# A two-layer block: the SSD scan's products as hi and lo columns, and its modulation sums moved into the first layer

**Profiler page.** The page is one execution under the profiler, slowest core; times in us unless marked ns, Lnnn a source line. Parts: engine busy times, 40 slices in busy tenths (PEclk is TensorE's granted clock), DMA queues, the critical chain, the costliest instruction groups (busy, mean ns, idle before and its releaser), DMA issues.

```text
span 1637.4 us, 19978 instructions
## 1 busy us (share of the span) xinstructions
PE 1608.3 (98%) x7698; PEld 1315.5 (80%) x7698; DVE 699.7 (43%) x870; ACT 533.6 (33%) x774; POOL 500.9 (31%) x442
## 2 busy tenths in 40 slices
PE   7999999999999999999999999999999999999998
PEld 7878888888888888888886665788888888888886
DVE  4342544447543333322545654554435543333223
ACT  4322332223532222312444453322225422222121
POOL 2870001310288000185102685187001871000000
PEclk9999999999999999999999999999999999999999
DMA  6533122222454334243221232154322453332331
GB/s 195 169 114 102 52 78 53 77 77 82 150 154 140 91 102 115 94 156 135 79 89 52 65 111 83 52 159 130 97 100 77 133 152 102 102 90 89 103 116 51
DMA packets 189293, 170.86 MB, mean 104 GB/s; under 512 B 20656, under 2 KB 161968, under 8 KB 189232
## 3 DMA queue, kind: packets, MB, share of 16 engines
q1 hardware_dynamic: 181168, 144.84, 29.3%
q0 software_dynamic: 8064, 25.20, 4.9%
HBM read 167.91 MB, written 2.10 MB: 104 GB/s over the span
## 4 chain that ended last, share of the span: by engine, by line
PE 93%; DVE 4%; ACT 2%; POOL 1%; issue 1%; DMA 0%; DVEq 0%; SPq 0%; ACTq 0%
PE bank L1497 28%; PE bank L1499 27%; PE bank L1498 27%; PE bank L1842 1%; PE bank L1700 1%; PE bank L1716 1%; DVE w_lo L1059 1%; PE bank L1767 1%; PE bank L1791 1%; PE bank L1620 1%; PE bank L1708 1%; POOL inv_rms L630 1%; PE bank L1661 0%; PE bank L1830 0%; PE bank L1736 0%
## 5 line engine op out<-in xcount | busy, mean ns | idle before, releaser
L1497 PE MATMUL bank<-h_hi,w_hi 128*128 128x512 f32 (+1 forms) x1504 | 574.7, 382 | 3.7 <-DVE h_lo L1087 1.6
L1499 PE MATMUL bank<-h_hi,w_lo 128*128 128x512 f32 (+1 forms) x1504 | 560.8, 373 | 0.0
L1498 PE MATMUL bank<-h_lo,w_hi 128*128 128x512 f32 (+1 forms) x1504 | 560.7, 373 | 0.0
L1059 DVE TENSOR_TENSOR w_lo<-raw,w_hi 128x2048 fp32r<-128x2048 f32 (+1 forms) x146 | 304.7, 2087 | 314.3 <-ACT w_hi L751 314.1
L1497 PEld LDWEIGHTS bank<-h_hi,w_hi 128*128 128x128 f32 x1504 | 285.2, 190 | 66.4 <-issue 15.0
L1499 PEld LDWEIGHTS bank<-h_hi,w_lo 128*128 128x128 f32 x1504 | 285.1, 190 | 49.9
L1498 PEld LDWEIGHTS bank<-h_lo,w_hi 128*128 128x128 f32 x1504 | 285.5, 190 | 49.2 <-issue 1.9
L751 ACT CAST w_hi<-raw 128x2048 fp32r<-128x2048 f32 (+1 forms) x146 | 244.1, 1672 | 212.7 <-PE bank L1499 212.7
L680 POOL TENSOR_SCALAR mod_raw<-mod_raw,c_silu 128x512 f32<-128x512 f32 x96 | 176.7, 1840 | 39.7 <-DMA mod_raw<-in_mod_w 35.7
L683 POOL TENSOR_TENSOR mod_acc<-mod_acc,mod_raw 128x512 f32<-128x512 f32 x96 | 143.9, 1499 | 8.2
L1497 PE MATMUL bank<-w_hi,act_hi 128*128 128x512 f32 x352 | 137.6, 391 | 0.0
(11 more groups left out here) (295 smaller groups left out, 1771.3 us busy)
## 6 DMA issues: line engine op xcount, KB each, us to landing
raw<-in_w_in SPq DMA_DIRECT2D x102, 512.0 KB, 4.5
mod_raw<-in_mod_w POOLq DMA_DIRECT2D x96, 256.0 KB, 3.2
raw<-in_w_ffn_in SPq DMA_DIRECT2D x44, 512.0 KB, 5.0
raw<-in_w_gate SPq DMA_DIRECT2D x22, 512.0 KB, 4.0
raw<-in_w_up SPq DMA_DIRECT2D x22, 512.0 KB, 5.2
raw<-in_w_down SPq DMA_DIRECT2D x20, 512.0 KB, 4.4
raw<-in_w_ffn_out SPq DMA_DIRECT2D x20, 512.0 KB, 4.2
raw<-in_w_out SPq DMA_DIRECT2D x8, 512.0 KB, 4.3
```

The source lines that it names most:

```text
L1059: ins = dve.tensor_tensor(w_lo[s][:, cols], raw[s][:, cols], w_hi[s][:, cols].bitcast(F32), ALU.subtract)
L1497: pe.matmul(o, st_hi, mv_hi, start=first, stop=False)
L1498: pe.matmul(o, st_hi, mv_lo, start=False, stop=False)
L1499: return pe.matmul(o, st_lo, mv_hi, start=False, stop=last)
```

**Old kernel.**

| what | before |
|---|---|
| time, median of 3 runs | 1,643.55 us |
| the profiled execution's own time | 1,639.18 us |
| its span | 1,637.4 us |
| TensorE busy | 1,608.3 us (98%) |
| VectorE / ScalarE / GpSimd busy | 699.7 / 533.6 / 500.9 us |
| chain that ended last | PE 93%, DVE 4%, ACT 2%, POOL 1%, issue 1% |

**Computes.**

```python
mod = jax.nn.silu(c) @ mod_w + mod_b
shift1, scale1, gate1, shift2, scale2, gate2 = [m[:, None, :] for m in jnp.split(mod, N_MOD, axis=-1)]
...
xdt = xh * dt[..., None]
...
decay_in = segsum_exp(a_cs.transpose(0, 1, 3, 2))
scores = jnp.einsum("bclhn,bcshn->bchls", cc, bc) * decay_in
y_diag = jnp.einsum("bchls,bcshp->bclhp", scores, xc)
...
y = ssd_scan(xh, dt, a_neg, bm, cm) + xh * d_skip.astype(jnp.float32)[:, None]
y = y.reshape(bsz, seq, SSM_INNER) * jax.nn.silu(z.astype(jnp.float32))
```

**Modification.** The inputs of the scan become one fp32r operand of 128 columns a head, 64 of the rounded inputs and 64 of the remainder; the decayed scores are copied as rounded g_hi by ScalarE, and their remainder g_lo is made by GpSimd. Two fp32r matmuls replace one fp32 matmul. VectorE adds the two halves of the result, head by head. The task's product is consumed three steps later instead of two; the projection's slices are one k-step for each task instead of two for every second. Modulation pair 3 moves from the second layer into the first: GpSimd sums it after pair 2, and TensorE reads it in the down product, after unit 5. Pairs 1 and 2 are read earlier, each in its own columns of bank 7. The row sums for the step sizes go ahead of VectorE's copies of v2.

```diff
             mod_pair(1)
             mod_pair(2)
+            mod_pair(3)
             post_norm(1)
...
-            mod_pair(3)
-            for c in range(4):
+            def square_y(c):
                 gp.wait_ge(y_gated, c + 1)
                 gp.tensor_tensor(z_t[:, c, :], y_ssm[:, c, :], y_ssm[:, c, :], ALU.mult).then_inc(sq_done, 1)
+
+            for s, (h, j) in enumerate(SSD_TASKS):
+                cols = slice(START[j], START[j] + WIDTH[j])
+                gp.wait_ge(g_hi_done, s + 1)
+                wait(gp, ys_done, s - 3)
+                gp.tensor_tensor(g_lo[:, cols], decay[j][:], g_hi[:, cols].bitcast(F32), ALU.subtract).then_inc(g_lo_done, 1)
+                if s % 8 == 6 and s > 8:
+                    square_y(s // 8 - 1)
+            square_y(3)
...
+            for j in range(NT):
+                act.wait_ge(xdt_done, j + 1)
+                act.copy(xdt[:, HEADS * j:HEADS * j + HEADS, 0:SSM_HD],
+                         xdt_tmp[:, j, :].rearrange("p (h d) -> p h d", d=SSM_HD)).then_inc(xdt_hi_done, 1)
...
+            for s in range(len(SSD_TASKS) + 1):
+                if s < len(SSD_TASKS):
+                    h, j = SSD_TASKS[s]
+                    act.wait_ge(dec_ready, s + 1)
+                    wait(act, g_lo_done, s - 3)
+                    act.activation(decay[j][:], bank[:, 4 + s % 2, 0:WIDTH[j]], ACT.Exp,
+                                   bias=nacs_col[:, HEADS * j + h:HEADS * j + h + 1]).then_inc(dec_done, 1)
+                if s > 0:
+                    j = SSD_TASKS[s - 1][1]
+                    act.wait_ge(g_ready, s)
+                    wait(act, ys_done, s - 4)
+                    act.copy(g_hi[:, START[j]:START[j] + WIDTH[j]], decay[j][:]).then_inc(g_hi_done, 1)
...
+                if k == 1:
+                    mod_columns(3, gain_4, True)
...
+            dve.wait_ge(row_mm, 2)
+            then(dve.tensor_scalar(ra, bank[0:HEADS, 4, :], bias_dt[0:HEADS, :], None, ALU.add))
+            dve.tensor_tensor(ra, ra, bank[32:32 + HEADS, 4, :], ALU.add).then_inc(row_lin, 1)
             for t in range(1, NT, 2):
                 wait_full(dve, n_v2, t)
                 dve.tensor_copy(v2[:, t, :], bank[:, t, 0:256]).then_inc(emptied[t], 1)
...
+                dve.tensor_tensor(xdt[:, cols, SSM_HD:], xdt_tmp[:, j, :].rearrange("p (h d) -> p h d", d=SSM_HD),
+                                  xdt[:, cols, 0:SSM_HD].bitcast(F32), ALU.subtract).then_inc(xdt_lo_done, 1)
...
+            def finish_head(h):
+
+
+                c, rows = h // 2, slice(SSM_HD * (h % 2), SSM_HD * (h % 2) + SSM_HD)
+                o = bank[:, 6 + h % 2, :]
+                dve.wait_ge(ys_done, NT * (h + 1))
+                then(dve.scalar_tensor_tensor(y_ssm[rows, c, :], xs_t[rows, c, :], d_col[rows, c:c + 1], o[0:SSM_HD, :],
+                                              ALU.mult, ALU.add))
+                dve.tensor_tensor(y_ssm[rows, c, :], y_ssm[rows, c, :], o[SSM_HD:P, :], ALU.add).then_inc(y_head, 1)
...
+                dve.tensor_tensor(decay[j][:], decay[j][:], cb[:, h // 4, START[j]:START[j] + WIDTH[j]], ALU.mult).then_inc(g_ready, 1)
                 if s in (0, 1):
                     split(n_sc + 2, part=s)
-                if s == 16:
+                if j == 3 and h > 0:
+                    finish_head(h - 1)
+                if s == 17:
                     take(n_sc + 1, 1, sc_raw[:, 3, PAD:PAD + TOK])
-                if s in (17, 18):
-                    split(n_mg, part=s - 17)
...
                     token_unit(n0 + j, act_hi, act_lo, u["k0"], j % 6 == 0, j == 5, STILL)
+                    if j == 5:
+                        pe.wait_ge(mod_out, 3)
+                        mod_columns(3)
...
-            f_pairs(n_up + 2, KF // 2 - 1)
+            f_pairs(n_up + 2, 5)
             mod_columns(1)
+            f_pairs(n_up + 12, KF // 2 - 6)
+            mod_columns(2)
             down(n_dn, 0)
...
-            for s in range(len(SSD_TASKS) + 2):
+            pe.wait_ge(xdt_lo_done, NT)
+            for s in range(len(SSD_TASKS) + 3):
                 if s < len(SSD_TASKS):
...
+                    pe.matmul(o[:, 0:WIDTH[j]], head_row(h), a_rows[:, P * j:TOK], start=True, stop=True)
+                    pe.matmul(o[:, 0:P], ident_r[:], mask_st[:], start=False, stop=True, skip_group_check=True).then_inc(dec_ready, 1)
+                    feature_tile(n_sc + 1 + s // 16, (s // 8) % 2, ks=range(s % 8, s % 8 + 1))
+                if s >= 3:
+                    h, j = SSD_TASKS[s - 3]
+                    pe.wait_ge(g_lo_done, s - 2)
+                    if j == 0:
+                        wait(pe, y_head, h - 1)
+                    for g in (g_hi, g_lo):
+                        ins = pe.matmul(bank[:, 6 + h % 2, P * j:TOK], xdt[:, HEADS * j + h, :], g[:, START[j]:START[j] + WIDTH[j]],
+                                        start=(j == 0 and g is g_hi), stop=(j == NT - 1 and g is g_lo))
+                    ins.then_inc(ys_done, 1)
```

More of the change, by code:

```diff
@@ L196, in build @@
         v2 = at("v2", A + 24, [P, NT, 256])
-        sc_raw = at("sc_raw", A + 16, [P, 6, TOK + PAD])
+        sc_raw = at("sc_raw", A + 18, [P, 6, TOK + PAD])
         z_t = at("z_t", A + 32, [P, 4, TOK])
@@ L205, in build @@
         att = at("att", A + 64, [P, 2, TOK])
-        xdt = at("xdt", A + 60, [P, NT, TOK])
+        xdt = at("xdt", A + 60, [P, NT * HEADS, 2 * SSM_HD], F32R)
+        xdt_tmp = at("xdt_tmp", A + 76, [P, NT, TOK])
         xbc_raw = at("xbc_raw", A + 68, [P, 6, TOK + PAD])
-        cb = at("cb", A + 68, [P, 2, 1280])
-        decay = at("decay", A + 78, [P, 2, TOK])
-        g_ssd = at("g_ssd", A + 82, [P, 2, TOK])
+        cb = at("cb", A + 8, [P, 2, 1280])
+        decay = [at(f"decay{j}", A + kb, [P, TOK - P * j]) for j, kb in enumerate((56, 58, 30.5, 59.5))]
+        g_hi = at("g_hi", A + 76, [P, 1280], F32R)
+        g_lo = at("g_lo", A + 81, [P, 1280], F32R)
         a_rows = at("a_rows", A + 86, [P, TOK], F32R)
@@ L323, in build @@
         short_done, sc_hi_done, sc_lo_done = sems("short_done", "sc_hi_done", "sc_lo_done")
-        xs_turned, xdt_done, cb_ready, cb_done = sems("xs_turned", "xdt_done", "cb_ready", "cb_done")
-        dec_ready, dec_done, g_ready, ys_done, y_pair = sems("dec_ready", "dec_done", "g_ready", "ys_done", "y_pair")
+        xs_turned, xdt_done, xdt_hi_done, xdt_lo_done, cb_ready, cb_done = sems(
+            "xs_turned", "xdt_done", "xdt_hi_done", "xdt_lo_done", "cb_ready", "cb_done")
+        dec_ready, dec_done, g_ready, g_hi_done, g_lo_done, ys_done, y_head = sems(
+            "dec_ready", "dec_done", "g_ready", "g_hi_done", "g_lo_done", "ys_done", "y_head")
         y_gated, sq_done, ss_ready, ms2_ready, rr_ready = sems("y_gated", "sq_done", "ss_ready", "ms2_ready", "rr_ready")
@@ L991, in _ @@
                 act.copy(cb[:, g, START[j]:START[j] + WIDTH[j]], bank[:, 4 + s % 4, 0:WIDTH[j]]).then_inc(cb_done, 1)
[L992 to L997, removed]
+            for s in range(len(SSD_TASKS) + 1):
[10 more added lines that the diff above has]
+                    act.copy(g_hi[:, START[j]:START[j] + WIDTH[j]], decay[j][:]).then_inc(g_hi_done, 1)
                 if s in (0, 1):
                     split(n_sc + 2, part=s)
-                if s == 16:
+                if s == 17:
                     take(n_sc + 1, 0, sc_raw[:, 2, PAD:PAD + TOK])
-                if s in (17, 18):
-                    split(n_mg, part=s - 17)
+                if s in (18, 19):
+                    split(n_mg, part=s - 18)
             take(n_sc + 2, 0, sc_raw[:, 4, PAD:PAD + TOK])
@@ L1190, in mod_columns @@
                 dve.wait_ge(mod_read, pair + 1)
+                src = bank[:, 7, KD * pair:KD * pair + KD]
                 if scale:
-                    ins = dve.scalar_tensor_tensor(dst[:], bank[:, 7, 0:KD], 1.0, dst[:], ALU.add, ALU.mult)
+                    ins = dve.scalar_tensor_tensor(dst[:], src, 1.0, dst[:], ALU.add, ALU.mult)
                 else:
-                    ins = dve.tensor_copy(dst[:], bank[:, 7, 0:KD])
+                    ins = dve.tensor_copy(dst[:], src)
                 ins.then_inc(mod_out, 1)
@@ L1306, in _ @@
             dve.wait_ge(small_2_in, 16 * SMALL_2)
+            dve.wait_ge(mod_read, 3)
             mod_columns(1, gain_3, True)
+            mod_columns(2, shift_col[1], False)
             post_norm(1, n_dn, 6, None, xn_1, gain_3, shift_col[0])
@@ L1318, in _ @@
                     take(n_qk2 + j, 1, qk2[:, 3, :])
+            dve.memset(xbc_raw[:, :, 0:PAD], 0.0).then_inc(pads_zero, 1)
             split(n_v2 + 1)
+            dve.wait_ge(row_mm, 2)
+            then(dve.tensor_scalar(ra, bank[0:HEADS, 4, :], bias_dt[0:HEADS, :], None, ALU.add))
+            dve.tensor_tensor(ra, ra, bank[32:32 + HEADS, 4, :], ALU.add).then_inc(row_lin, 1)
             for t in range(1, NT, 2):
@@ L1322, in _ @@
                 dve.tensor_copy(v2[:, t, :], bank[:, t, 0:256]).then_inc(emptied[t], 1)
[L1323 to L1328, removed]
```

(41 more changed lines are left out.)

**Outcome.** About level: a run takes 0.46% more time than it did.

The changed kernel took 1,649.82 us (median of 6 runs, 1,647.49 to 1,651.45) against 1,643.03 us of the kernel before (6 runs): ratio 1.0046, interval 1.0035 to 1.0056, so 6.8 us slower. The profiled execution of the kernel before took 1,639.18 us, 3.85 us under the median of its runs; differences read between the two traces come out about that much larger than the timed one (spans 1,637.4 and 1,648.7, 11.3 us).

What follows compares the result with a forecast made beforehand. TensorE, busy 98% of the span, was taken to bound the kernel. Terms: scan -12, inputs +1.2, row sums -1, wait +14, lower clock +2, about +4 us: 1,647.5 us, range 1,639 to 1,655.

Steps and rivals of the forecast that it cites:

- Its largest term, the scan's: Second layer's scan loop: two fp32r passes replace two 618 ns records per 512-wide task; loop saves about 12 us.
- this wait at 14 us: Down product, first layer: TensorE reads the fourth sums at 750, they end near 764; nothing later gives the wait back.
- A loss of 2 us from a lower clock: After TensorE's pause for the fourth modulation sums, a lower clock may cost 2 us.
- stay just under: Scan: VectorE (933 ns per 512-wide product, two more ops a head) and GpSimd (1,042 ns per 512 columns) stay below TensorE's pace.
- only the weight splits sticking out: Scan: the weight splits at two heads stick out above TensorE's pace; no separate size given.
- the 5.9 that the forecast gave it: Scan: TensorE needs about 5.9 us a head, with widths 512 to 128, twelve feature matmuls and switch gaps.
- The wait before the first attention score: Second layer: row sums moved ahead of the copies remove about 1 us of TensorE's 1.63 us wait.
- The split of the inputs: Ahead of the scan's loop: splitting the inputs costs 1.2 us.
- where 11.8 were forecast: Forecast terms outside the pause: scan -12 us, split of the inputs +1.2, row sums -1.
- where 16 were: Forecast terms of the pause in the down product: 14 us of waiting and 2 us of lower clock.
- The other side: Scan at TensorE's bare columns, 5 us a head, no clock loss: 1,637 us; chance of a faster kernel 0.2.

**Why the prediction was right, and where its terms were off.**

The forecast was 4 us slower, 1,647.5 us; measured were 6.8 us slower, 1,649.82. The balance it rested on held: the scan gains, the moved sums cost more. Its largest term, the scan's, did not.

- **The main cause.** The fourth modulation sums (pair 3) were put on GpSimd in the first layer, where they were ready at 764 us, and TensorE was made to read them after unit 5 of the down product, at about 751 us. It stood 12.81 us for them, with nothing to fill the pause and nothing later that gave it back. Reading two units later, with everything else kept, the kernel took 1,632.45 us, 17.4 us less than the changed kernel and 9.9 us less than the kernel before. The move alone, on the kernel before, cost 13.9 us. The forecast had this wait at 14 us.
- **The clock.** A loss of 2 us from a lower clock behind the pause was forecast; the rows show 4.2 us (the read 3.40 us instead of 1.70, twelve matmuls 5.19 us instead of 2.72, granted clock 0.52). This term was too small by half. With 52 matmuls in the pause whose result nobody reads, the clock stayed at 1.00, and the kernel took 1,646.65 us, 3.2 us less. The Trainium skill, page "TensorE: Matmul & The Clock Gate", section "What's actually happening", says that the throttled state is the default and activity releases it; the trace agrees, 0.52 behind the pause and 1.00 from 773 to 800 us.
- **The scan.** This is the term that was off most: 12 us were forecast from the loop, and the traces show 5.2 (60.78 to 55.57 us). The failed step is that VectorE and GpSimd would "stay just under" TensorE's pace with only the weight splits sticking out. Their prices were the means of one wide shape each in the old trace. VectorE's 512-wide product, the one priced, fell from 933 to 772 ns, but the 256-wide one went from 628 to 1,171, beside GpSimd's new subtractions. GpSimd's 512 columns were priced at the 1,042 ns of a squaring; the subtraction took 1,371, and at least 1.29 us, as an add of two tiles did before. With GpSimd's subtractions cut to one column the 256-wide product took 423 ns and the loop 49.8 us; with the weight splits moved apart as well the loop took 44.7 us, while the splits moved alone gained nothing. These runs had the later read, whose loop took 54.1 us, so GpSimd's subtractions, the splits and the low clock behind the waits hold 9.4 us of it together. TensorE's own pace is 5.1 us a head, less than the 5.9 that the forecast gave it. Low clock is a part that the forecast of the scan left out: over the loop the granted clock was 0.91 in the changed kernel, at most 5.0 us by an estimate (0.09 of 55.57), and 1.00 in the loop of 44.7 us.
- **VectorE beside GpSimd.** The 256-wide product took 423 ns without GpSimd's long subtractions and 1,225 with them. The Trainium skill, page "GPSIMD Engine Reference", section "8. Key points", says that GpSimd shares its SBUF interfaces with VectorE and contends with instructions of two SBUF inputs. The trace agrees for this product, which has two.
- **The small terms.** The wait before the first attention score shrank by 1.0 us (1.63 to 0.61), as forecast. The low clock behind that wait went too (0.50 over 5.89 us before, 1.00 after), 2.0 us that the forecast did not count. The split of the inputs cost about 0.8 us where 1.2 was forecast (from the first transpose to the loop 7.29 us instead of 6.46).
- **Where the sum was lucky.** In the two traces the terms are +17.0 for the pause with its clock, -5.2 for the loop, -1.0 and -2.0 at the first attention score, +0.8 for the inputs, and +1.7 for a stretch near 300 us that no edit touches, whose clock happened to be lower in this trace (0.83 from 298 to 308 us, 1.00 in the kernel before): 11.3 us, the difference of the spans. The timed difference is 6.8 because the profiled execution of the kernel before was 3.85 us faster than the median of its runs, and that of the changed kernel 0.6 us slower than its own. So a scan put too high by 6.8 us by the traces moved the sum by less than 3. By the timed runs the two halves came nearer: the change without the pause gained 9.9 us where 11.8 were forecast, and the pause cost 17.4 where 16 were.
- **The other side.** As the way to a faster kernel the forecast named a scan at 5 us a head without a clock loss, 1,637 us. That pace exists, 5.1 us, but only with GpSimd's remainder left out and VectorE's splits moved; and the larger way to the faster side, reading the sums two units later, was not seen as one.

What stays open: how the 3.85 us by which the profiled execution of the kernel before lay under its median divide over its stages, and how the 9.4 us of the loop divide between GpSimd's own length, VectorE's products, the splits and the clock.

**What to carry to other kernels.**

When work of a slow engine is moved earlier, set its end, from the durations in the trace, against the place where the bound engine reads it: here 74 us of sums started at 690 us and were read at 751, and moving the read 16 us turned a loss of 6.8 us into a gain of 9.9. Count a pause of TensorE with the slow matmuls behind it: 12.81 us of waiting cost 17. VectorE's durations from a trace in which GpSimd does something else are not its durations after the change: here 628 ns became 1,171. And where a pipeline has two tight places, relieving one can show nothing, as the splits moved alone did, or only a part, as the short remainder did with 4.3 of 9.4 us.

**What the runs showed of the hardware that was not expected.**

- By these rows VectorE's product does not run slower beside GpSimd's subtraction; it stands until the subtraction ends. From the timelines of GpSimd and of VectorE in the run with the later read (start, us, engine, line, work):

```profile
990.59 1.28 POOL L739 TENSOR_TENSOR g_lo<-decay,g_hi 128x512 fp32r<-128x512 f32 x1 [1.28 <-ACT g_hi L1021]
...
990.92 1.23 DVE L1441 TENSOR_TENSOR decay<-decay,cb 128x256 f32<-128x256 f32 x1 [0.59 <-ACT decay L1015]
...
991.83 1.19 POOL L739 TENSOR_TENSOR g_lo<-decay,g_hi 128x384 fp32r<-128x384 f32 x1
...
992.07 1.10 DVE L1441 TENSOR_TENSOR decay<-decay,cb 128x128 f32<-128x128 f32 x1
```

  The 256-wide product ends 0.28 us after the subtraction it began beside, in all eight heads; the 128-wide one 0.15 us after it in six, and in the two heads where no subtraction ran it took 0.28 and 0.29 us. So the short products suffered most: with the subtractions at full length the 256-wide one took 1,225 ns and the 128-wide one 886 (423 and 290 with one column), the 512-wide one, which began when GpSimd did nothing or was at the end of an operation, 739 (691).
- Behind a wait of 3.28 us in the scan the next matmul ran at the low clock (0.79 us long, 0.39 before). At the start of the loop the first task came at the low clock in the changed kernel (0.77 us) and at the high one in the run with the later read (0.47 us), after the same wait of 0.56 us and the same work ahead of it.
- The spread of the runs goes with the granted clock: two runs of the kernel before on one chip took 1,639.01 us at 0.997 and 1,643.57 us at 0.994. If 0.003 of the span is lost clock, that is 4.9 us, an estimate from these two rows alone; the measured difference is 4.6. The traces show one place where it varies: from 298 to 308 us, where all kernels run the same code, the granted clock was 1.00 in the kernel before and in the move alone, 0.83 in the changed kernel and three others, and 0.66 in the remaining two.
